# A scan tile's state and own outputs one round later, in one f32 block with the next tile's transposes; weight rounding ahead of the state copy

## Chip, cores and metric

The kernel runs on the 8 cores of one Trainium2 chip, one program per core, with no exchange between cores. The metric is the device time in microseconds of the slowest core, as the median of several executions. A profile shows one execution, on its slowest core.

## The reference

One layer of a hybrid encoder for 1024 tokens of width 1024 (16 learned meta tokens go ahead of them and are dropped at the end):

- `h = rmsnorm(x)`, and one input projection of `h` into parallel branches.
- Branch A: `y_a = a_b * conv3(a_c * a_x) * silu(a_z)`, width 512.
- Branch B: a Mamba-2 scan of width 1024 with 16 heads of 64, two groups of B and C with 128 states: causal conv of 4 taps and silu over `x`, `B`, `C`; `dt = softplus(...)`; the state decays by `exp(dt * a)` and takes up `B dt x`; the output is `C state`, plus `d_skip * x`, gated by `silu(b_z)` and normalised.
- Branch C: GLU, conv of 31 taps, layer norm, silu, gated by `silu(c_z)`, width 512.
- The concatenation goes through one output projection, an rms norm, and is added to `x`.

Everything is f32.

## The kernel before

Each core has 128 tokens of its own and does the scan's prefix of 912 tokens again, so it holds 1040 tokens. Products with weights run as three f32r products (`products`, L686; `unit`, L748; `out_tile`, L1003): weights and activations are split into a rounded part (`w_hi`, `h_hi`) and the rest (`w_lo`, `h_lo`). SP loads weight tiles of 512 KB into eight slots, ScalarE rounds each to `w_hi` (L436), VectorE subtracts to `w_lo` (L1072). The halo tiles of branches A and C (`halo_tile`, L733), the transposes and the scan run in plain f32.

Branch B's `x` has eight tiles of 128 channels (two heads each). The program is a list of rounds n = 1 to 7 written out by hand for every engine, with counting semaphores between them. In round n TensorE projects tile n in three chunks of tokens (`long_chunk`), and then works on four tiles of other branches (`GROUP[n]`: halo tiles up to round 3, units of 512 columns of the gates from round 4, eight of them in round 7). Between the chunks it handles tile n-1 of the scan:

- `turn` (L888) transposes the tile's tokens in three groups r = 0, 1, 2 (four, four and one transposes), all into the PSUM bank `bT`; each waits until VectorE has read the group before (`expand`, L1311, which scales by decay and writes `xdd`, or `xd` for the core's own tokens).
- `add_state` (L902) sums `B^T xdd` over eight token tiles into bank `bS`; an f32 matmul shows as two passes in the trace, so it has 16 of them, in two halves.
- ScalarE's `state_copy` (L577) copies the sum to SBUF.
- `own_y` (L917) makes the core's own outputs from `xd` and `state` in bank `bY` (6 passes); VectorE's `finish_y` (L1331) reads them in three operations.

On TensorE, round n has chunk 0, r = 0, chunk 1, r = 1 and the first half of the state, chunk 2, r = 2 and the second half, then the group, with `own_y` in its middle. VectorE evacuates each chunk (`evac_long`, L1107), does the scan's conv taps (`ssm_tap`), 25 conformer taps per round until they are done (`conf_some`), the `w_lo` (`split_until`), and evacuates the halo tiles. These use two PSUM banks in turn, so a halo tile waits (`short_free`) for the evacuation of the one two before it. ScalarE does the first conv tap (`first_tap`), silu over a finished tile (`silu`, L515), the gates (`quad`, L547), `w_hi` (its own `split_until`) and the state copy. On VectorE this stands at the end of every round n (shortened):

```
            evac_long(("x", n), 2)
            expand(n - 1, 2)
            split_until(x + 5)
            if n < 4:
                conf_some(10)
            for i in range(4):
                t = GROUP[n][i]
                if t[0] in HALO:
                    halo(t)
```

Behind round 7 follow the last tile's state and the 16 output tiles; ScalarE's `head_b` squares and rounds branch B's outputs, VectorE's `rest_b` makes their rest.

Of the kernel before, what the change touches and what calls it, by code (L numbers as in the profile page):

```python
# [86 lines left out]
def hybrid_mixer_kernel(nc, x_chunks, x_own, w_tiles, w_dt, params, post_g, out):  # L87
# [105 lines left out]
    bT, bS, bY = 5, 6, 7  # L193

# [229 lines left out]
    def _(eng):  # L424
# [183 lines left out]
        for n in range(1, N_B):  # L608
# [5 lines left out]
            split_until(x + 2)  # L614
# [18 lines left out]
            if n == 6:  # L633
                eng.wait_ge(cvar_done, 1)
                act(rstd[:], ps[:, bY, 0:P], ACT.Sqrt, bias=prm_col("ln_eps")).then_inc(csd_done, 1)
            first_tap(2 + n, 1, xr[n % 2], xs[n % 2])
            state_copy(n - 1)
# [45 lines left out]
    def _(eng):  # L683
# [204 lines left out]
        def turn(n, r):  # L888

            if r == 0:  # L890
                eng.wait_ge(silu_done, 3 + n)
            if n == 0 and r == 0:
                eng.wait_ge(cb_ready, 1)
            if (n, r) != (0, 0):

                eng.wait_ge(expanded, 3 * n + r)
            for i in range(4 if r < 2 else 1):
                a, w = TOK_TILES[4 * r + i]
                last = eng.transpose(ps[0:w, bT, P * i:P * (i + 1)], xs[n % 2][:, a:a + w], ident[:])  # L899
            last.then_inc(turned, 1)  # L900

        def add_state(n, half):  # L902

            eng.wait_ge(expanded, 3 * n + half + 1)
            if half == 0:
                if n:

                    eng.wait_ge(state_copied, n)
                else:
                    eng.wait_ge(ea_exp, 3)  # L910
                    eng.wait_ge(b_copied, 4)
            for m in range(4 * half, 4 * half + 4):
                last = mm(ps[:, bS, 0:P], b_tok[0:PT, n // 4, m, :], xdd[0:PT, m, :], start=(m == 0), stop=(m == NPT - 1))  # L913
            if half:
                last.then_inc(state_done, 1)

        def own_y(n):  # L917
# [4 lines left out]
            if n:  # L922
                eng.wait_ge(y_read, n)
            else:

                eng.wait_ge(ea_exp, 4)
            if n == N_B - 3:

                eng.wait_ge(csd_done, 1)
            for h in range(2):  # L930
                mm(ps[:, bY, 0:P], xd[n % 2][:, h, :], e_all[:, 2 * n + h, :], start=(h == 0), stop=(h == 1))
            mm(ps[:, bY, P:2 * P], state[:], c_own[:, n // 4, :], start=True, stop=True).then_inc(y_done, 1)

        def c_mean():

            eng.wait_ge(csum_done, 2)
            eng.wait_ge(y_read, N_B - 3)
            mm(ps[:, bY, 0:P], ones_c[:], csum[:, 0, :], start=True, stop=True).then_inc(cmean_done, 1)

        def c_var():  # L940

            eng.wait_ge(csqs_done, 2)
            mm(ps[:, bY, 0:P], ones_c[:], csq[:, 0, :], start=True, stop=True).then_inc(cvar_done, 1)
# [16 lines left out]
        for n in range(1, N_B):  # L960
# [4 lines left out]
            turn(n - 1, 0)  # L965
# [4 lines left out]
            turn(n - 1, 1)  # L970
            if n == N_B - 2:
                c_mean()
            if n == 6:
                eng.wait_ge(ga_ready, 1)
                turn_gate("ga_t", g_tok[0])
            if n > 1:
                add_state(n - 1, 0)
            else:
                broadcast_cum(3)
            long_chunk(x, 2)  # L980
            turn(n - 1, 2)
            if n == 1:
                add_state(n - 1, 0)
            add_state(n - 1, 1)
            for i, t in enumerate(GROUP[n]):
# [8 lines left out]
                if n == N_B - 1:  # L994
                    if i == 5:
                        eng.wait_ge(*short_free_after("z0"))
                        turn_gate("z0_t", g_tok[1])
                        turn(n, 0)
                    if i == 7:
                        turn(n, 1)  # L1000
# [628 lines left out]
```

## Time and profile before

| | |
|---|---|
| median of 3 runs | 264.41 us (264.38 to 265.79) |
| the profiled execution | 266.42 us |
| its span, on the slowest core (core 3) | 264.7 us |
| spans of the other cores | 261.5 to 262.9 us |
| mean granted TensorE clock, core 3 | 0.987 (others 0.993 to 0.998) |
| busy: TensorE, VectorE, ScalarE, GpSimd | 254.1, 221.2, 135.9, 18.5 us |

The span goes from the first to the last instruction of the core. PE is TensorE's matmuls, PEld its weight loads, DVE is VectorE, ACT ScalarE, POOL GpSimd, SP the engine that issues the loads. A row of the timeline has start, duration, engine, line, operation, out<-in by the program's names and shapes, and the count of merged instructions; a bracket tells idle time before it and what ended it. Matmuls overlap, so their pace is read from start to start. All rows are of core 3.

### The profile page before, as it was taken

The numbers are of one execution on the slowest core, as the hardware profiler recorded it, in microseconds if no ns is written. First come the engines' busy times: TensorE is split into PE (matmuls) and PEld (weight loads), VectorE is DVE, ScalarE is ACT, GpSimd is POOL, SyncE is SP. The second block draws the span as 40 slices with busy tenths as digits, with TensorE's granted clock in tenths as the row PEclk, the third lists the DMA queues.
The fourth block names the chain that finished last, engine by engine and source line by source line (L and its number), as shares of the span: only waits on it lengthen the run. The fifth ranks groups of instructions, "written<-read, shape, count | busy, mean of one in ns | idle before, by whom it ended". The sixth has DMA issues, their size and how long they took to land.

```text
span 264.7 us, 4390 instructions; the slowest of 8 cores (261.5 to 264.7 us)
## 1 busy us (share of the span) xinstructions
PE 254.1 (96%) x1689; PEld 237.9 (90%) x1689; DVE 221.2 (84%) x448; ACT 135.9 (51%) x199; POOL 18.5 (7%) x28
## 2 busy tenths in 40 slices
PE   7799999999999999999999999999999999999991
PEld 7697689999999999999999999998998998888881
DVE  1687993998899985898689989979998849989983
ACT  2688651782687640301212344252484467678943
POOL 3003000000000000000000000000410000012603
PEclk9989999999999999999999999999999999999997
DMA  5999522503620363055058028118107406999922
GB/s 141 290 335 340 206 82 81 162 0 106 201 91 0 92 215 95 9 189 200 0 143 245 12 84 269 46 60 260 79 4 201 194 5 185 309 284 334 297 100 79
DMA packets 11652, 39.87 MB, mean 151 GB/s; under 512 B 1264, under 2 KB 2032, under 8 KB 11632
## 3 DMA queue, kind: packets, MB, share of 16 engines
q1 hardware_dynamic: 11488, 39.54, 47.5%
q8 instruction: 13, 0.21, 0.3%
q10 hardware_dynamic: 144, 0.07, 0.2%
q14 instruction: 7, 0.06, 0.1%
HBM read 39.07 MB, written 0.52 MB: 150 GB/s over the span
## 4 chain that ended last, share of the span: by engine, by line
PE 57%; DVE 30%; issue 4%; ACT 4%; DMA 3%; SPq 1%; DVEq 0%; ACTq 0%
PE ps L694 9%; PE ps L696 9%; PE ps L695 9%; DVE w_lo L1072 9%; PE ps L744 8%; DVE y_c L1365 6%; DVE xs L1131 4%; DMA w_raw<-w_tiles 3%; PE ps L913 3%; PE ps L899 2%; PE ps L758 2%; PE ps L759 2%; PE ps L760 2%; DVE x_in L1091 2%; DVE xr L1116 2%
## 5 line engine op out<-in xcount | busy, mean ns | idle before, releaser
L694 PE MATMUL ps<-h_hi,w_hi 128*128 128x346 f32 (+3 forms) x224 | 75.2, 336 | 0.0
L696 PE MATMUL ps<-h_hi,w_lo 128*128 128x346 f32 (+3 forms) x224 | 72.9, 325 | 0.0
L695 PE MATMUL ps<-h_lo,w_hi 128*128 128x346 f32 (+3 forms) x224 | 72.7, 325 | 0.0
L1072 DVE TENSOR_TENSOR w_lo<-w_raw,w_hi 128x1024 fp32r<-128x1024 f32 x42 | 51.1, 1238 | 4.5 <-ACT w_hi L436 4.5
L694 PEld LDWEIGHTS ps<-h_hi,w_hi 128*128 128x128 f32 x224 | 42.2, 188 | 1.3 <-issue 0.6
L695 PEld LDWEIGHTS ps<-h_lo,w_hi 128*128 128x128 f32 x224 | 42.2, 188 | 0.3
L696 PEld LDWEIGHTS ps<-h_hi,w_lo 128*128 128x128 f32 x224 | 42.1, 188 | 0.4
L436 ACT ACTIVATE w_hi<-w_raw 128x1024 fp32r<-128x1024 f32 x42 | 42.0, 1046 | 0.5 <-DMA w_raw<-w_tiles 0.5
L512 ACT ACTIVATE xs<-xr,prm 128x694 f32<-128x694 f32 (+1 forms) x16 | 13.1, 820 | 52.6 <-DVE xr L1116 52.6
L744 PE MATMUL ps<-h_own,w_raw 128*128 128x130 f32 (+2 forms) x288 | 37.4, 285 | 0.0
L744 PEld LDWEIGHTS ps<-h_own,w_raw 128*128 128x128 f32 x288 | 35.8, 190 | 0.0
L1365 DVE SCALAR_TENSOR_TENSOR y_c<-u,prm,y_c 128x128 f32<-128x128 f32 x120 | 32.9, 347 | 0.0
L1131 DVE SCALAR_TENSOR_TENSOR xs<-xr,prm,xs 128x1040 f32<-128x1040 f32 x24 | 31.1, 1297 | 1.1 <-ACT xs L512 0.9
L1116 DVE TENSOR_TENSOR xr<-ps,rbc 128x346 f32<-128x346 f32 (+4 forms) x30 | 15.1, 515 | 13.2 <-PE ps L696 10.7
L517 ACT ACTIVATE xs<-xs 128x1040 f32<-128x1040 f32 x8 | 8.6, 1074 | 29.0 <-DVE xs L1131 29.0
L913 PE MATMUL ps<-xdd,b_tok 114*128 114x128 f32 x128 | 16.7, 275 | 0.0
L758 PE MATMUL ps<-w_hi,h_hi 128*128 128x512 f32 x40 | 16.4, 409 | 0.0
L913 PEld LDWEIGHTS ps<-xdd,b_tok 114*128 114x128 f32 x128 | 15.5, 192 | 0.3
L759 PE MATMUL ps<-w_lo,h_hi 128*128 128x512 f32 x40 | 15.8, 395 | 0.0
L760 PE MATMUL ps<-w_hi,h_lo 128*128 128x512 f32 x40 | 15.7, 393 | 0.0
L1080 DVE SCALAR_TENSOR_TENSOR h_lo<-x_in,prm,h_hi 128x228 fp32r<-128x228 f32 (+2 forms) x24 | 12.4, 576 | 1.6 <-ACT h_hi L445 1.4
L393 POOL TENSOR_TENSOR csum<-y_c 128x256 f32<-128x256 f32 x1 | 2.3, 2252 | 162.4 <-DVE y_c L1365 162.4
(187 smaller groups left out, 377.3 us busy)
## 6 DMA issues: line engine op xcount, KB each, us to landing
w_raw<-w_tiles SPq DMA_DIRECT2D x61, 512.0 KB, 5.1
x_in<-x_chunk SPq DMA_DIRECT2D x2, 940.0 KB, 14.7
x_in<-x_chunk SPq DMA_DIRECT2D x2, 684.0 KB, 10.7
more_raw<-w_tiles SPq DMA_DIRECT2D x2, 512.0 KB, 7.8
x_in<-x_chunk SPq DMA_DIRECT2D x4, 228.0 KB, 7.8
w_raw<-w_tiles SPq DMA_DIRECT2D x2, 256.0 KB, 8.6
pg<-post_g SPq DMA_DIRECT2D x1, 512.0 KB, 8.0
x_tm<-x_own SPq DMA_DIRECT2D x1, 512.0 KB, 8.9
```

The source lines that it names most:

```text
L436: act(halves("hi", s), halves("raw", s), ACT.Copy).then_inc(whi_done, 1)
L694: mm(dst, hi, h_hi[:, k, a:a + w], start=(k == 0), stop=False)
L695: mm(dst, hi, h_lo[:, k, a:a + w], start=False, stop=False)
L696: last = mm(dst, lo, h_hi[:, k, a:a + w], start=False, stop=(k == KD - 1))
L744: last = mm(ps[:, short_bank(tile), 0:w], w_raw[:, slot(t), k * P:(k + 1) * P], h_own[:, k, HW - w:HW], start=(k == 0), stop=(k == KD - 1))
L758: mm(dst, h_hi[:, k, PREFIX:L], hi, start=(k == 0), stop=False)
L759: mm(dst, h_hi[:, k, PREFIX:L], lo, start=False, stop=False)
L760: last = mm(dst, h_lo[:, k, PREFIX:L], hi, start=False, stop=(k == KD - 1))
L913: last = mm(ps[:, bS, 0:P], b_tok[0:PT, n // 4, m, :], xdd[0:PT, m, :], start=(m == 0), stop=(m == NPT - 1))
L1072: eng.tensor_tensor(halves("lo", s), halves("raw", s), halves("hi", s).bitcast(F32), ALU.subtract).then_inc(wlo_dve, 1)
L1131: ins = eng.scalar_tensor_tensor(dst[:], xr[b][:, k:k + L], w[:, k:k + 1], dst[:], ALU.mult, ALU.add)
L1365: ins = eng.scalar_tensor_tensor(y_c[:, i, :], src, w[:, k:k + 1], y_c[:, i, :], ALU.mult, ALU.add)
```

## The change

TensorE now handles the scan in one block behind chunk 0 of each round from 2 on: the whole state of tile n-2, all three groups of transposes of tile n-1, and the own outputs of tile n-2. The three groups go into three banks (`turned_at`): r = 0 into `bT`, r = 1 into `bS`, over the state, r = 2 into the end of `bY`. So r = 1 waits for the state copy, r = 2 for the reading of earlier outputs. Tile 0's transposes stand in round 1 between its second and third halo tile; tile 6's state and outputs and tile 7's transposes stand behind the sixth unit of round 7. VectorE's `expand` and `finish_y` move to one place behind chunk 0. ScalarE rounds up to tile x+4 (`x` being the index of the round's own tile) and then copies the state, ahead of its first tap.

```
 # ScalarE
-            split_until(x + 2)
+            split_until(x + 2 if n == 1 else x + 4)
+            if n > 1:
+                state_copy(n - 2)
...
             first_tap(2 + n, 1, xr[n % 2], xs[n % 2])
-            state_copy(n - 1)
...
         quad("z0", ACT.Silu)
+        state_copy(n - 1)
         split_until(OUT0 + 2)
         quad("z1", ACT.Silu)
         head_b(0, 4)
-        split_until(OUT0 + 5)
         state_copy(n)
         split_until(OUT0 + 6)
 # TensorE
-        def turn(n, r):
...
+        def turn(n):
+            eng.wait_ge(silu_done, 3 + n)
+            if n:
+                eng.wait_ge(expanded, 3 * n)
...
+            for r in range(3):
+                if r == 1 and n:
+                    eng.wait_ge(state_copied, n)
+                if r == 2 and n > 1:
+                    eng.wait_ge(y_read, n - 1)
...
+                for i in range(4 if r < 2 else 1):
+                    a, w = TOK_TILES[4 * r + i]
+                    last = eng.transpose(turned_at(r, w, i), xs[n % 2][:, a:a + w], ident[:])
+                last.then_inc(turned, 1)
...
             long_chunk(x, 0)
             if n == 1:
                 broadcast_cum(2)
-            turn(n - 1, 0)
+            else:
+                add_state(n - 2)
+                turn(n - 1)
+                if n == 6:
+                    c_mean()
+                own_y(n - 2)
...
             long_chunk(x, 1)
-            turn(n - 1, 1)
...
-            if n > 1:
-                add_state(n - 1, 0)
-            else:
+            if n == 1:
                 broadcast_cum(3)
             long_chunk(x, 2)
-            turn(n - 1, 2)
-            if n == 1:
-                add_state(n - 1, 0)
-            add_state(n - 1, 1)
             for i, t in enumerate(GROUP[n]):
...
-                if n == N_B - 2 and i == 0:
+                if n == 1 and i == 1:
+                    turn(0)
+                if n == 6 and i == 0:
                     c_var()
-                if i == (1 if t[0] in HALO else 3):
+                if n == N_B - 1 and i == 5:
+                    add_state(n - 1)
+                    eng.wait_ge(*short_free_after("z0"))
+                    turn_gate("z0_t", g_tok[1])
+                    turn(n)
                     own_y(n - 1)
...
         out_tile(0)
-        add_state(n, 0)
+        add_state(n)
         out_tile(1)
-        turn(n, 2)
-        add_state(n, 1)
         out_tile(2)
...
         turn_gate("z1_t", g_tok[0])
+        own_y(n)
         out_tile(3)
-        own_y(n)
 # VectorE
-            expand(n - 1, 0)
...
             conf_some(6)
+            if n > 4:
+                split_until(x + 2)
+            if n > 1:
+                expand(n - 1, 0)
+                expand(n - 1, 1)
+                finish_y(n - 2)
+                expand(n - 1, 2)
...
             evac_long(("x", n), 1)
-            expand(n - 1, 1)
...
+            conf_some(9)
             split_until(x + 4)
-            conf_some(9)
             evac_long(("x", n), 2)
-            expand(n - 1, 2)
...
-                if i == (1 if t[0] in HALO else 3):
-                    finish_y(n - 1)
+                if n == 1 and i == 1:
+                    for r in range(3):
+                        expand(0, r)
...
         expand(n, 1)
+        finish_y(n - 1)
+        expand(n, 2)
+        split_until(OUT0 + 1)
         eng.wait_ge(t_done, 3)
         gate_b(0, 4, "z0_t").then_inc(s_evac[SI["z0_t"] % 2], 1)
-        split_until(OUT0 + 3)
-        expand(n, 2)
         split_until(OUT0 + 5)
...
-        split_until(OUT0 + 10)
+        split_until(OUT0 + 11)
```

The layer norm's statistics of branch C move from the first to the third 128 columns of `bY` (`conf_stat`).

## Rows read from the trace of the kernel before

**Rows 1.** Waits over the whole span: who waited for whom, total us, times, longest.

```profile
DVE w_lo L1072 <- ACT w_hi L436: 4.5, 7, 1.4
...
PEld ps L1019 <- DVE w_lo L1072: 1.3, 4, 0.4
...
PEld ps L899 <- DVE xdd L1320: 0.4, 1, 0.4
```

**Rows 2.** VectorE's timeline near the end.

```profile
250.19 5.76 DVE L1072 TENSOR_TENSOR w_lo<-w_raw,w_hi 128x1024 fp32r<-128x1024 f32 x5
```

**Rows 3.** TensorE's timeline, round 2 behind chunk 2.

```profile
111.08 0.27 PE L899 MATMUL ps<-ident,xs 128*128 128x128 f32 x1
...
112.08 3.74 PE L744 MATMUL ps<-h_own,w_raw 128*128 128x130 f32 x32
115.66 0.61 PE L931 MATMUL ps<-e_all,xd 128*128 128x128 f32 x4
...
116.33 3.74 PE L744 MATMUL ps<-h_own,w_raw 128*128 128x130 f32 x32
```

**Rows 4.** TensorE's timeline, round 4: half a state, then chunk 2.

```profile
150.43 1.06 PE L913 MATMUL ps<-xdd,b_tok 114*128 114x128 f32 x8
151.25 0.40 PE L694 MATMUL ps<-h_hi,w_hi 128*128 128x346 f32 x1
151.48 0.32 PE L695 MATMUL ps<-h_lo,w_hi 128*128 128x346 f32 x1
```

**Rows 5.** TensorE's timeline: round 4's first unit to the end of round 5's chunk 0.

```profile
156.07 0.48 PE L758 MATMUL ps<-w_hi,h_hi 128*128 128x512 f32 x1
...
161.72 0.61 PE L931 MATMUL ps<-e_all,xd 128*128 128x128 f32 x4
...
162.31 0.41 PE L694 MATMUL ps<-h_hi,w_hi 128*128 128x348 f32 x1
...
166.22 0.60 PE L899 MATMUL ps<-ident,xs 128*114 128x128 f32 x4
```

**Rows 6.** VectorE's timeline, round 2 behind chunk 2.

```profile
111.28 0.52 DVE L1116 TENSOR_TENSOR xr<-ps,rbc 128x346 f32<-128x346 f32 x1 [1.06 <-PE ps L696]
111.72 0.28 DVE L1326 TENSOR_TENSOR xd<-ps,dt 128x128 f32<-128x128 f32 x1
111.92 1.22 DVE L1072 TENSOR_TENSOR w_lo<-w_raw,w_hi 128x1024 fp32r<-128x1024 f32 x1
113.05 2.71 DVE L1365 SCALAR_TENSOR_TENSOR y_c<-u,prm,y_c 128x128 f32<-128x128 f32 x10
115.67 0.29 DVE L1221 TENSOR_TENSOR tc<-ps,rbc 128x130 f32<-128x130 f32 x1
```

**Rows 7.** Timelines of TensorE and ScalarE, round 6: a small product and its reader.

```profile
199.42 0.38 PE L943 MATMUL ps<-csq,ones_c 128*128 128x128 f32 x2
...
199.84 0.37 ACT L635 ACTIVATE rstd<-ps,prm 128x128 f32<-128x128 f32 x1 [0.91 <-PE ps L943]
```

**Rows 8.** ScalarE's timeline, rounds 5 and 7: silu, roundings, state copy, a gate.

```profile
163.91 1.07 ACT L517 ACTIVATE xs<-xs 128x1040 f32<-128x1040 f32 x1 [1.30 <-DVE xs L1131]
...
173.63 2.94 ACT L436 ACTIVATE w_hi<-w_raw 128x1024 fp32r<-128x1024 f32 x3
...
180.48 0.26 ACT L583 ACTIVATE state<-ps 128x128 f32<-128x128 f32 x1
...
205.80 0.67 ACT L554 ACTIVATE g_tok<-ps,r_tok 128x512 f32<-128x512 f32 x1
```

**Rows 9.** VectorE's timeline, round 5: first and last row of a stretch without gaps.

```profile
174.71 2.36 DVE L1072 TENSOR_TENSOR w_lo<-w_raw,w_hi 128x1024 fp32r<-128x1024 f32 x2 [1.39 <-ACT w_hi L436]
...
181.10 3.98 DVE L1131 SCALAR_TENSOR_TENSOR xs<-xr,prm,xs 128x1040 f32<-128x1040 f32 x3
```

**Rows 10.** Windows: length, busy PE, PEld, DVE, ACT, POOL; clock; DMA share; GB/s.

```profile
8.00:12.00 4.00, 2.81 (x14) 2.06 (x14) 2.63 (x6) 2.14 (x5) 0.00 (x0) 1.00 0.95 275
12.20:15.60 3.40, 3.40 (x16) 3.40 (x17) 2.48 (x6) 2.41 (x6) 0.00 (x0) 0.50 1.03 340
```

More of the change, by code:

```diff
@@ L193, in hybrid_mixer_kernel, with turned_at @@
     bT, bS, bY = 5, 6, 7
+    y_own, y_state, conf_stat = (ps[:, bY, P * i:P * (i + 1)] for i in range(3))
+    def turned_at(r, rows, i=0, n=1):
+        a = P * i if r < 2 else HALF - P
+        return ps[0:rows, (bT, bS, bY)[r], a:a + P * n]
     def prm_col(name, j=0, n=1):
@@ L886, in c_by_b, with add_state @@
             last.then_inc(cb_done, 1)
-        def turn(n, r):
-            if r == 0:
-                eng.wait_ge(silu_done, 3 + n)
-            if n == 0 and r == 0:
-                eng.wait_ge(cb_ready, 1)
[L894 to L906, printed above, removed]
-                    eng.wait_ge(state_copied, n)
-                else:
-                    eng.wait_ge(ea_exp, 3)
-                    eng.wait_ge(b_copied, 4)
-            for m in range(4 * half, 4 * half + 4):
+        def turn(n):
[3 more added lines that the diff above has]
+            else:
+                eng.wait_ge(cb_ready, 1)
+                eng.wait_ge(ea_exp, 4)
+            for r in range(3):
+                if r == 1 and n:
+                    eng.wait_ge(state_copied, n)
+                if r == 2 and n > 1:
+                    eng.wait_ge(y_read, n - 1)
+                if r == 2 and n == N_B - 2:
+                    eng.wait_ge(csd_done, 1)
+                for i in range(4 if r < 2 else 1):
+                    a, w = TOK_TILES[4 * r + i]
+                    last = eng.transpose(turned_at(r, w, i), xs[n % 2][:, a:a + w], ident[:])
+                last.then_inc(turned, 1)
+        def add_state(n):
+            eng.wait_ge(expanded, 3 * n + 2)
+            if n:
+                eng.wait_ge(state_copied, n)
+            else:
+                eng.wait_ge(b_copied, 4)
+            for m in range(NPT):
                 last = mm(ps[:, bS, 0:P], b_tok[0:PT, n // 4, m, :], xdd[0:PT, m, :], start=(m == 0), stop=(m == NPT - 1))
-            if half:
-                last.then_inc(state_done, 1)
+            last.then_inc(state_done, 1)
         def own_y(n):
@@ L923, in own_y @@
                 eng.wait_ge(y_read, n)
[L924 to L929, printed above, removed]
             for h in range(2):
-                mm(ps[:, bY, 0:P], xd[n % 2][:, h, :], e_all[:, 2 * n + h, :], start=(h == 0), stop=(h == 1))
-            mm(ps[:, bY, P:2 * P], state[:], c_own[:, n // 4, :], start=True, stop=True).then_inc(y_done, 1)
+                mm(y_own, xd[n % 2][:, h, :], e_all[:, 2 * n + h, :], start=(h == 0), stop=(h == 1))
+            mm(y_state, state[:], c_own[:, n // 4, :], start=True, stop=True).then_inc(y_done, 1)
         def c_mean():
             eng.wait_ge(csum_done, 2)
-            eng.wait_ge(y_read, N_B - 3)
-            mm(ps[:, bY, 0:P], ones_c[:], csum[:, 0, :], start=True, stop=True).then_inc(cmean_done, 1)
+            mm(conf_stat, ones_c[:], csum[:, 0, :], start=True, stop=True).then_inc(cmean_done, 1)
         def c_var():
             eng.wait_ge(csqs_done, 2)
-            mm(ps[:, bY, 0:P], ones_c[:], csq[:, 0, :], start=True, stop=True).then_inc(cvar_done, 1)
+            eng.wait_ge(expanded, 3 * (N_B - 2))
+            mm(conf_stat, ones_c[:], csq[:, 0, :], start=True, stop=True).then_inc(cvar_done, 1)
         long_chunk(("x", 0), 0)
@@ L964, in _ @@
                 broadcast_cum(2)
-            turn(n - 1, 0)
+            else:
+                add_state(n - 2)
[3 more added lines that the diff above has]
+                own_y(n - 2)
+            if n == 6:
+                eng.wait_ge(ga_ready, 1)
+                turn_gate("ga_t", g_tok[0])
             if n == N_B - 1:
@@ L1334, in finish_y @@
             eng.wait_ge(ea_exp, n // 2 + 1)
[L1335 removed]
+            step(eng.tensor_tensor(ytmp[:], y_state, ea[:, n, :], ALU.mult))
             after()
[L1337 removed]
+            eng.tensor_tensor(ytmp[:], y_own, ytmp[:], ALU.add).then_inc(y_read, 1)
             eng.wait_ge(y_read, n + 1)
```

31 lines of the change are left out of this document (7 added, 24 removed).

## The prediction

> **What bounds the kernel now.** I read the page's shares of the engines first: TensorE is busy nearly all the time, but of a pipelined stream that says little. Then the list of waits: behind the opening TensorE waits for hardly anyone. Its weight loads wait 0.4 us once for VectorE's `xdd` (in round 6) and 1.3 us in all for `w_lo` near the end, while VectorE loses 4.5 us to ScalarE's `w_hi` [rows 1]. Then TensorE's timeline, row against row: between about 60 and 232 us each matmul starts where the one before lets it. So **TensorE's instruction stream is the bound**: work moved about on it costs nothing, a wait put into it costs its whole length, and work elsewhere counts only where TensorE comes to wait for it. Near the end VectorE runs its last five `w_lo` without a break to 255.95 us [rows 2] and is as late as TensorE.
>
> **What the change removes: switches and two waits.** No matmul goes or comes, so only the borders can pay. Leaving an f32 run: a pass takes 0.112 us (32 in 3.58 [rows 3]), eight should take 0.89 and take 0.82 [rows 4], so the last is some 0.07 short; the first f32r matmul behind it takes 0.23 [rows 4] in place of 0.16 (24 in 3.91 us [rows 5]), so 0.07 to 0.08 long. A switch nets to about 0.01 us; I allow 0.02 ahead of the 512-column units. By the code some 17 f32 runs fewer are left from round 2 to the end: **-0.2 us**, between 0 and -0.4. The wait for `xdd` goes, since the three groups of transposes now write three banks: **-0.3 us** of its 0.4 [rows 1], as a load's wait lies partly under the matmul before.
>
> **What it takes away as cover: the third halo tile of rounds 2 and 3.** This is a large term. A halo tile's PSUM bank is free when VectorE has evacuated the tile two before it. In round 2 TensorE ends chunk 2 at 111.08, spends 1.0 us on transposes and state, 3.58 on two halo tiles, 0.67 on own outputs, and begins the third tile at 116.33 [rows 3]. VectorE begins the evacuation of chunk 2 at 111.28, after waiting 1.06 us for it, then does `expand` 2 (0.20 to the next start), `w_lo` and ten conformer taps, and evacuates the first halo tile from 115.67 to 115.96 [rows 6]. TensorE finds the bank free with 0.37 us to spare. After the change the 1.0 and the 0.67 stand ahead of chunk 1, and the third tile is wanted at 111.08 + 3.58 = 114.66. VectorE saves only the 0.20: its ten taps still stand ahead of the halo loop, and it can't start earlier, as it waits for chunk 2. It ends at 115.76, TensorE goes on at about 115.81: a wait of 1.15 us. Round 3 has the same lists. **+2.3 us**; bounds 1.2, if half the taps were out of the way, and 2.6.
>
> **What it adds: state copies inside the block.** The block is: state of tile n-2 (16 passes, 1.78 us), transposes r = 0 of tile n-1 (0.44), then r = 1, which writes the state's bank and so waits for `state_copied`, then r = 2 and own outputs. All of TensorE is queued behind that wait. The nearest row for the reply: ScalarE starts at 199.84, 0.31 us after the second pass of another small product began (199.42 + 0.11 [rows 7]); the copy takes 0.26 [rows 8]; I add 0.05 for the way back, an estimate. That is 0.62 after the last state pass began, against 0.11 + 0.44 = 0.55 of TensorE's own work: **0.1 us** in each of rounds 2 and 3, where ScalarE has nothing ahead of the copy.
>
> In rounds 4 to 7 it has: silu of tile n-1, four weight tiles to round, then the copy. Place them from the round's start T. TensorE wants r = 1 at 3.91 (chunk 0 [rows 5]) + 1.78 + 0.44 = T+6.13. Silu waits for VectorE's scan taps of the round before. There VectorE waits for chunk 1, which ends 3.91 (chunk 2) + 5.65 (units, 156.07 to 161.72 [rows 5]) = 9.55 us ahead of T. Then come 0.2 and 0.44 for the evacuation [rows 6], and the nine conformer taps, three `w_lo`, an evacuation and the scan taps that today stand from 174.71 to 185.08, 0.2 of these 10.37 for an `expand` [rows 9]: 10.8 us, so the taps end at T+1.2. Silu takes 1.07, and four `w_hi` 3.92 (three in 2.94) [rows 8]: T+6.2, with the copy and the way back T+6.55. **TensorE waits 0.4 us** in rounds 5 and 6. In round 4, behind a halo round, the ten conformer taps stand ahead of the scan taps: they end about T+1.5, a wait of 0.75. In round 7 ScalarE has a gate of 0.67 [rows 8] ahead of the four tiles, but taps that end some 0.4 earlier, an estimate: 0.6. Sum of rounds 2 to 7: **+2.35 us**; bounds 0.6 (0.1 in each, as if ScalarE were always in time) and 4.
>
> The rounding moved ahead is no new work on ScalarE. No DMA is moved: SP's loads follow the tiles that free their slots, the last of the four before T, and ScalarE comes for them from T+2.3 on. `expand` and `finish_y` go to a place where VectorE runs behind TensorE, and wait little. In round 6 the conformer's mean joins the block and waits for POOL's sums; by the same count these are there just before; if not, the 4 holds it.
>
> **Round 1**, whose transposes now stand between its second and third halo tile: the wait for silu goes, but the broadcast of the last group comes ahead of the exponentials that free its bank, and the third halo tile is wanted earlier, as above. I take **+0.4 us**, between -0.3 (a wait like that for `xdd`) and one halo wait, +1.15.
>
> **The tail.** Tile 6's `finish_y`, three small operations, moves into VectorE's tail, which is full [rows 2]; ScalarE's rounding of the fourth to sixth output tile now stands behind `head_b` and the last state copy, which wait for VectorE's gate and for the state. Against that, VectorE can run ahead during TensorE's new waits. Bounds -1.3 (its waits for `w_lo` all go [rows 1]) and +1.5; I take **+0.5**, nearer to no change than either.
>
> **The sum**: -0.2 - 0.3 + 2.3 + 2.35 + 0.4 + 0.5 = **+5.05 us**. The profiled execution took 266.4 us, 2.0 above the median of 264.41: its slowest core had half the clock for 3.4 us [rows 10], which is 1.7 us of work lost. By its own time the sum gives 271.5; I carry it to the median: 264.4 + 5.05 = **269.5 us**.
>
> **Rivals.**
> *The clock falls behind a new wait.* For: in rows 10 TensorE was busy for 2.81 of 4 us, and the granted clock then stood at 0.50, the 1.2 GHz level, for 3.4 us; the halo waits are as long as the 1.2 us that were idle there. Against: nothing else in rounds 1 to 7 has such a wait today, so no row shows it there. One such fall on the core that ends last costs 1.7 us: 271.2. The Trainium skill (TensorE: Matmul & The Clock Gate, "HAM oscillation") puts the falls down to long idle gaps between bursts; by that rule waits of this length leave the clock up, and the sum stays at 269.5. The trace disagrees in so far as 1.2 us of idle time in all stood ahead of its 0.50.
> *ScalarE is in time.* If silu starts earlier than I place it, rounds 4 to 7 wait 0.1 each: 269.5 - 1.75 = 267.7. Against: the taps are chained to chunk 1's end.
> *Faster: VectorE's lost 4.5 us is the true brake.* Place: VectorE between chunk 2 and the first halo evacuation, and in the tail. With `w_hi` early it runs ahead, no halo bank is late, the tail's waits go: -0.2 - 0.3 - 1.3 + 0.6 = -1.2, 263.2 us. It decides where the halo evacuation ends within 3.6 us of chunk 2's end. Against: VectorE already waits for chunk 2 in that round [rows 6], so being ahead doesn't help it there. Half of this is no change.
>
> **How the numbers follow.** Forecast 0.58; ScalarE in time 0.14; the clock falls 0.12; faster 0.09; no change 0.07. About 0.5%, 1.3 us, is what a measurement of this kernel can tell from no change, so faster 0.09, same 0.07, slower 0.84. The range goes down by 1.1 for the halo tiles, 1.75 for the copies and 0.65 of the small terms, to 266.0, and up by one fall of the clock and 1.3 of the bounds of copies and tail, to 272.5. The fast case lies outside.
>
> **What would show it.** In the changed profile: TensorE's third halo tile of rounds 2 and 3 starting 1.1 us late, for VectorE's `tc` evacuation; TensorE waiting at the transposes for ScalarE's `state`, 0.1 in two rounds and 0.4 to 0.8 in four, with `w_hi` directly ahead of that copy; state to own outputs in one f32 run; VectorE's wait for `w_hi` mostly gone. I am wrong if the halo tiles run without a gap, or if the waits stand and the time doesn't move, which would mean that TensorE was not the bound.

## The result, and the profile after

The changed kernel takes 273.62 us in the median (272.30 to 274.36), the kernel before on the same chip 265.59: a ratio of 1.0292, 95% interval 1.0254 to 1.0329, some 7.7 us. That is slower, as forecast, but outside the range given (266.0 to 272.5). The profiled execution took 273.1 us, its span is 271.4. TensorE is busy for 94% of it, and the page shows that its clock is no cause: in every slice it is granted at the upper level (2.4 GHz). Rows of the changed kernel are of core 7, its slowest, those of the experiments of core 4.

```profile
PE 255.6 (94%) x1689; PEld 237.9 (88%) x1689; DVE 221.1 (81%) x448; ACT 136.1 (50%) x199; POOL 21.4 (8%) x28
...
PEclk9999999999999999999999999999999999999999
```

To see where the time went, cut TensorE's timeline at the first matmul of each round's chunk 0. Up to round 6 these stretches differ by no more than 0.06 us between the cores, so each is a sharper measure than the time of the whole. Medians of the eight cores, in us; of the work, 2.45 us (the first state and own outputs, 1.78 + 0.67) moved from round 1 to the part from round 7 on, and is taken out in the last two columns:

| part | before | after | new cost | forecast |
|---|---|---|---|---|
| round 1 | 24.68 | 23.14 | +0.91 | +0.4 |
| round 2 | 22.06 | 23.52 | +1.46 | +1.25 |
| round 3 | 22.02 | 23.50 | +1.48 | +1.25 |
| round 4 | 20.46 | 20.98 | +0.52 | +0.75 |
| round 5 | 20.44 | 20.98 | +0.54 | +0.4 |
| round 6 | 21.66 | 23.00 | +1.34 | +0.1 |
| round 7 to the end | 60.27 | 64.16 | +1.44 | +1.1 |
| sum | | | +7.69 | +5.25, less 0.2 for switches |

The list of waits from round 1 to the end names what filled it (who waited for whom, total us, times, longest). Against [rows 1], where TensorE waited for `w_lo` and once for `xdd` and for nobody else worth a row, there are new partners:

```profile
DVE w_lo L1071 <- ACT w_hi L443: 4.9, 4, 2.0
...
PEld ps L913 <- ACT state L590: 2.7, 6, 0.7
...
PE ps L752 <- DVE tc L1220: 2.2, 2, 1.1
...
PEld ps L1020 <- DVE w_lo L1071: 1.7, 3, 1.0
...
PEld ps L948 <- POOL csq L402: 0.8, 1, 0.8
PEld ps L775 <- ACT g_tok L561: 0.6, 1, 0.6
PEld ps L884 <- ACT ea L570: 0.6, 1, 0.6
...
PE ps L752 <- DVE sg L1220: 0.5, 1, 0.5
PEld ps L942 <- POOL csum L402: 0.5, 1, 0.5
```

A weight load's wait (PEld) lies partly under the matmul before it. What a wait costs is read from the starts of two matmuls, less the usual step; where the step ahead of the wait is an f32r one, the longer first step behind it (0.34 us for 0.23 at 512 columns) is counted in. VectorE and TensorE in round 2, timelines of the two:

```profile
110.61 0.52 DVE L1115 TENSOR_TENSOR xr<-ps,rbc 128x346 f32<-128x346 f32 x1 [0.33 <-PE ps L704]
111.05 1.22 DVE L1071 TENSOR_TENSOR w_lo<-w_raw,w_hi 128x1024 fp32r<-128x1024 f32 x1
112.18 2.71 DVE L1364 SCALAR_TENSOR_TENSOR y_c<-u,prm,y_c 128x128 f32<-128x128 f32 x10
114.81 0.29 DVE L1220 TENSOR_TENSOR tc<-ps,rbc 128x130 f32<-128x130 f32 x1
```
```profile
110.42 3.73 PE L752 MATMUL ps<-h_own,w_raw 128*128 128x130 f32 x32
115.24 1.02 PE L752 MATMUL ps<-h_own,w_raw 128*128 128x130 f32 x7 [1.09 <-DVE tc L1220]
```

The two halo tiles should end their 32 passes at 110.42 + 3.58 = 114.00 and the third start there; it starts at 115.24, 0.14 after the evacuation that lasts from 114.81 to 115.10. That is the picture of [rows 3, 6], with the cover gone: 1.24 us. Rounds 4 to 6 show the state's copy behind the four roundings, and round 6 POOL's two sums besides:

```profile
144.75 3.88 ACT L443 ACTIVATE w_hi<-w_raw 128x1024 fp32r<-128x1024 f32 x4
148.54 0.26 ACT L590 ACTIVATE state<-ps 128x128 f32<-128x128 f32 x1
```
```profile
147.99 0.60 PE L913 MATMUL ps<-ident,xs 128*114 128x128 f32 x4
148.84 0.76 PE L913 MATMUL ps<-ident,xs 128*114 128x128 f32 x5 [0.25 <-ACT state L590]
...
191.84 0.49 PE L942 MATMUL ps<-csum,ones_c 128*128 128x128 f32 x2 [0.27 <-POOL csum L402]
...
202.77 0.49 PE L948 MATMUL ps<-csq,ones_c 128*128 128x128 f32 x2 [0.32 <-POOL csq L402]
```
```profile
190.47 1.31 POOL L402 TENSOR_TENSOR csum<-csum 128x128 f32<-128x128 f32 x1
...
201.93 0.79 POOL L402 TENSOR_TENSOR csq<-csq 128x128 f32<-128x128 f32 x1
```

POOL's second addition for the mean ends at 191.78, and TensorE goes on at 191.84; that for the variance at 202.72, TensorE at 202.77. From start to start the costs are: state copy 0.41, 0.48, 0.48 and 0.60 in rounds 4 to 7, mean 0.43, variance 0.60, quad z0's gate 0.58, `w_lo` in the tail 0.81 and 0.39, and in round 1 0.49 (broadcast for `ea`) and 0.67 (third halo tile).

### The profile page after: what moved, and what is told of

It reads as the page before. It is cut to its first block, busy times and chain, and to the rows that moved or that the text cites. A ratio compares the mean times of both kernels' runs of the same rounds, so it can differ in the third digit from the quotient of the medians.

```text
span 271.4 us, 4390 instructions; the slowest of 8 cores (269.1 to 271.4 us)
## 1 busy us (share of the span) xinstructions
PE 255.6 (94%) x1689; PEld 237.9 (88%) x1689; DVE 221.1 (81%) x448; ACT 136.1 (50%) x199; POOL 21.4 (8%) x28
## 4 chain that ended last, share of the span: by engine, by line
PE 39%; DVE 37%; ACT 10%; DMA 5%; issue 4%; POOL 2%; SPq 2%; DVEq 0%; ACTq 0%
DVE w_lo L1071 10%; DVE xs L1130 8%; PE ps L702 7%; PE ps L704 7%; PE ps L703 7%; DVE y_c L1364 5%; ACT w_hi L443 5%; PE ps L752 5%; DMA x_in<-x_chunk 5%; DVE h_lo L1079 2%; DVE xr L1115 2%; PE ps L913 2%; PE ps L925 2%; DVE e_all L1299 1%; PE ps L936 1%
## 5 line engine op out<-in xcount | busy, mean ns | idle before, releaser
L702 PE MATMUL ps<-h_hi,w_hi 128*128 128x346 f32 (+3 forms) x224 | 74.4, 332 | 0.0
L1071 DVE TENSOR_TENSOR w_lo<-w_raw,w_hi 128x1024 fp32r<-128x1024 f32 x42 | 50.5, 1224 | 4.9 <-ACT w_hi L443 4.9
L1079 DVE SCALAR_TENSOR_TENSOR h_lo<-x_in,prm,h_hi 128x228 fp32r<-128x228 f32 (+2 forms) x24 | 14.4, 658 | 2.3 <-ACT h_hi L452 2.3
L925 PE MATMUL ps<-xdd,b_tok 114*128 114x128 f32 x128 | 15.6, 275 | 0.0
```

The costliest lines, as they stand in the source:

```text
L702: mm(dst, hi, h_hi[:, k, a:a + w], start=(k == 0), stop=False)
L1071: eng.tensor_tensor(halves("lo", s), halves("raw", s), halves("hi", s).bitcast(F32), ALU.subtract).then_inc(wlo_dve, 1)
L1079: eng.scalar_tensor_tensor(h_lo[:, k, a:a + w], x_in[c][:, k, :], prm_col("pre_g", k), h_hi[:, k, a:a + w].bitcast(F32), ALU.mult, ALU.sub ...
```

## The experiments

The ratio is to the kernel before, on the same chip, with its 95% interval. "From round 7 on" and the rounds are TensorE's stretches as above. The question behind the first four: does each new wait cost its own length, so that it can be taken back one by one?

**The conformer's taps behind the halo tiles (rounds 1 to 3).**

```
-            if n < 4:
-                conf_some(10)
             for i in range(4):
...
-            if n >= 4:
-                conf_some(10)
+            conf_some(10)
```

> The changed kernel with one order undone: on VectorE the ten conformer taps of rounds 1 to 3 come behind the round's four halo tiles, not ahead of them. Theory A (TensorE's stream is the bound, and each new wait costs its own length): the waits ahead of the third halo tile go, 0.67 us in round 1 and 1.25 in each of rounds 2 and 3, together 3.2; rounds 4 to 7 stay as they are; time 270.4 where the changed kernel has 273.6 (ratio to the kernel before 1.017). Theory B (VectorE is so late by now that a wait removed on TensorE comes back at its next one): 273.6, with rounds 2 and 3 shorter and the rounds behind them longer by as much.

Measured: 270.40 us, 1.0174 (1.0149 to 1.0199). Rounds 1 to 3 are 22.38, 22.20 and 22.17, down by 0.76, 1.32 and 1.33; round 4 falls by 0.32 as well, as round 3's scan taps come ahead of those ten there too and ScalarE's SiLU starts 0.6 us earlier in the round; nothing behind gets longer (64.11 from round 7 on). Four halo tiles now run as one row:

```profile
108.94 7.31 PE L752 MATMUL ps<-h_own,w_raw 128*128 128x130 f32 x64
```

Theory A holds: the wait was the taps' place, and cost what it lasted.

**The copy of the state ahead of the roundings** (the second part of the change undone).

```
-            split_until(x + 2 if n == 1 else x + 4)
+            split_until(x + 2)
             if n > 1:
                 state_copy(n - 2)
```

> The changed kernel with its second part undone: ScalarE rounds only up to the round's second weight tile ahead of the copy of the state, and the others behind it, as in the kernel before. Theory A (the state copy's waits of TensorE come from the roundings queued ahead of the copy): 0.41, 0.48, 0.48 and 0.60 us in rounds 4 to 7 fall to 0.1 each, -1.5; in round 6 TensorE then comes to the conformer's mean 0.4 earlier and waits 0.4 more for POOL, so -1.1 in all, 272.5. Theory B (those roundings are wanted early, since VectorE waits 4.9 us for them): VectorE's wait for w_hi grows by over 1 us and TensorE's waits for w_lo with it; 273.6 or slower.

Measured: 273.92 us, 1.0302 (1.0280 to 1.0325): no gain. The state's waits did go: rounds 4 and 5 fall to 20.66 and 20.59. But round 6 rises from 23.00 to 24.11: TensorE now waits 0.83 there for the mean and 1.71 for the variance. ScalarE's timeline in that round shows why: three roundings that were put off stand ahead of the square that POOL sums.

```profile
195.93 2.94 ACT L443 ACTIVATE w_hi<-w_raw 128x1024 fp32r<-128x1024 f32 x3
198.78 0.62 ACT L639 ACTIVATE csq<-y_c 128x512 f32<-128x512 f32 x1
```

So neither theory as put: A's price of the copies was right, and its sum missed the variance. VectorE's wait for `w_hi` grew by 1.0 us (4.9 to 5.9), as B said, yet TensorE's waits for `w_lo` did not grow at all.

**The conformer's mean and variance later in round 6.**

```
-                if n == 6:
-                    c_mean()
                 own_y(n - 2)
...
             long_chunk(x, 1)
+            if n == 6:
+                c_mean()
...
-                if n == 6 and i == 0:
+                if n == 6 and i == 1:
                     c_var()
```
(On ScalarE the square root moves behind `first_tap(2 + n, 1)`; the mean waits for `expanded` too.)

> The changed kernel with TensorE's two matmuls of the conformer's statistics later in round 6: the mean behind chunk 1 (not ahead of it), the variance behind the group's second unit (not its first), and ScalarE's square root behind its second first tap. Theory A (they wait for POOL's sums, 0.43 us and 0.8): round 6 shorter by 1.0 to 1.3, the others unchanged, 272.5. Theory B (a later mean makes VectorE's subtraction, POOL's second sum and the variance later, and the transposes of round 7 wait for the square root): round 6 shorter, round 7 longer by as much or more, 273.6 or slower.

Measured: 272.54 us, 1.0279 (1.0207 to 1.0351), which alone couldn't tell it from the changed kernel; the stretches can. Round 6 takes 21.86 in place of 23.00, the others are as they were (round 7 on 64.16). Theory A: POOL's sums cost 1.14 us.

**ScalarE's order in the tail.**

```
         quad("z1", ACT.Silu)
-        head_b(0, 4)
+        split_until(OUT0 + 5)
         state_copy(n)
+        head_b(0, 4)
         split_until(OUT0 + 6)
```

> The changed kernel with ScalarE's order in the tail altered: the roundings of output tiles 3 to 5 and the last state copy come ahead of the squares and y_hi of heads 0 to 3. Theory A (TensorE's wait of 0.81 us for w_lo at 251 and of 0.39 at 262 goes back to VectorE's 2.0 us wait for w_hi at 241.5 to 243.5): the first wait goes, the second may stay; the part from round 7 on 0.8 to 1.2 shorter, 272.6. Theory B (VectorE's own work in the tail, the gate, the last head and the eight remainders, sets the end, or the weights' transfers do): within 0.3 of 273.6.

Measured: 273.55 us, 1.0287 (1.0271 to 1.0304). From round 7 on the median core is 0.58 shorter (63.58), the worst not (64.34). On that core the wait at 251 is gone, and 0.45 and 1.15 us stand at 259 and 260 instead; the waits from 228 us on name the loads behind them:

```profile
ACT w_hi L443 <- DMA w_raw<-w_tiles: 3.7, 3, 1.7
...
PEld ps L1021 <- DVE w_lo L1072: 1.9, 2, 1.3
```

Nearer to B, though two cores gained 1.46 us (62.61, 62.62): the same order ends differently on different cores. By SyncE's own rows the loads of the output weights are issued some 1.4 us apart, with one hole of 5.9 us (229.6 to 235.5 in the changed kernel), at the place of the block; before, the widest was 2.8. Hence the next question: is it the block's place, or the engines' order?

**Round 7's block behind the seventh unit, alone.** `if n == N_B - 1 and i == 5:` becomes `i == 6`.

> The changed kernel with the block of round 7 (state, gate of z0, transposes, own outputs) behind the group's seventh unit, not its sixth. Theory A (the gate's transposes wait 0.58 us for ScalarE's quad z0, and the block holds back the release of weight slots, so that the loads of the last output tiles start late): the 0.58 goes, and one more slot is released ahead of the block; from round 7 on 0.6 to 1.1 shorter, 272.8. Theory B (the tail has its own bound, as the run with ScalarE's order altered there suggests, so that what is saved ahead of it is waited for in it): the 0.58 goes and the waits for w_lo grow by as much; 273.6.

Measured: 276.80 us, 1.0420 (1.0382 to 1.0458), 3 us worse than the changed kernel; from round 7 on 68.80. A miss for both theories. TensorE now stops 2.45 us ahead of the seventh unit, whose weights VectorE rounds behind the last scan taps and `y_lo`:

```profile
229.49 0.39 PE L768 MATMUL ps<-w_hi,h_lo 128*128 128x512 f32 x1
232.06 0.50 PE L766 MATMUL ps<-w_hi,h_hi 128*128 128x512 f32 x1 [2.18 <-DVE w_lo L1071]
```
```profile
227.64 2.63 DVE L1130 SCALAR_TENSOR_TENSOR xs<-xr,prm,xs 128x1040 f32<-128x1040 f32 x2
230.18 0.68 DVE L1510 TENSOR_TENSOR y_lo<-y_c,y_hi 128x512 fp32r<-128x512 f32 x1
230.79 2.35 DVE L1071 TENSOR_TENSOR w_lo<-w_raw,w_hi 128x1024 fp32r<-128x1024 f32 x2
```

So the block where the change put it covers a lateness of VectorE, which shows as soon as the block is gone from there. That is not all of the 4.64 us by which the stretch from round 7 on grew. Three cores (3, 5, 7) take 67.4 there, 3.3 more than the changed kernel; on the other five the granted clock fell to 0.50 for 3.4 us at most 1.5 us behind the wait, and they take 68.8 to 69.0. Windows of core 4 and core 3 behind the wait, with columns as in [rows 10]:

```profile
232.95:236.30 3.35, 3.35 (x15) 3.06 (x14) 0.19 (x1) 0.00 (x0) 0.00 (x0) 0.50 0.96 278
```
```profile
233.50:236.80 3.30, 3.30 (x27) 3.08 (x26) 0.64 (x1) 0.26 (x2) 0.00 (x0) 1.00 0.98 345
```

**All together, with the block behind the seventh unit.** The edits of the first three, the variance at `i == 2`, the block at `i == 6`, and in round 1 `silu(2, xs[0])` moved from ahead of the two sigmoids to behind `exps(3)`.

> The changed kernel with these together: the conformer's taps behind the halo tiles, the state's copy ahead of the roundings, the mean behind chunk 1 and the variance behind the group's third unit, round 7's block behind the seventh unit, and in round 1 ScalarE's two sigmoids ahead of, and its SiLU behind, the exponentials that the third broadcast waits for. Theory A (the sum of the new waits is all that the change cost): rounds 1 to 3 fall by 1.3, 1.3 and 1.3 us, 4 and 5 by 0.3 to 0.7, 6 by 1.5, round 7 and the tail by 0.6 to 1.2, in all 7.3 to 8.0; 265.6 to 266.3, the kernel before within 0.3%. Theory B (each engine has so little left that removed waits come back elsewhere): over 268.

Measured: 272.84 us, 1.0255 (1.0217 to 1.0294). Rounds 1 to 6 take 129.95 us in place of 135.12, as A has it; from round 7 on it is 67.76 (67.2 on the two cores whose clock stayed up), where A had a gain of 0.6 to 1.2. So A holds up to round 6, and the whole comes out as B has it. Putting all eight units ahead of the block (`i == 7`), with the last state behind the second output tile and the first output tiles rounded ahead of the block's copy and products, changes nothing:

> The kernel with all of these together, and besides all eight units of round 7 ahead of its block, the addition of the last head's state behind the second output tile, not the first, and ScalarE's and VectorE's roundings of the first output tiles ahead of the block's copy and products. Theory A (in the tail the loads of the last weight tiles are late because their slots are released late): SyncE's gap of 5.9 us between two loads of the tail goes, the waits for w_lo at the end with it, and it is 0.5 to 1.5 us below the kernel with all together, about 264.9. Theory B (the last head's chain of state, own outputs, gate and remainders then comes too late for the output tiles that need it): TensorE waits for y_lo or for the state instead, 1 us or more above the kernel with all together.

Measured: 273.00 us, 1.0261 (1.0216 to 1.0306); TensorE still waits 2.8 us ahead of the seventh unit. A miss for both: with that wait still there, the run doesn't tell what the loads cost.

**The early rounding alone, in the kernel before.** There `split_until(x + 2)` becomes `split_until(x + 2 if n == 1 else x + 4)`, and nothing else.

> The kernel before with one part of the change alone: ScalarE rounds the round's four next weight tiles ahead of its first tap (and so of the state's copy, which there comes behind the second first tap), not two. Theory A (TensorE has no wait for these in the kernel before, and the early rounding costs only where the state's copy stands right behind it): 265.6, no change within 0.3%, and VectorE's wait for w_hi (4.5 us) shorter. Theory B (VectorE's wait for w_hi is a brake): 0.5 to 1.5 us faster. Theory C (the earlier rounding delays the first tap and with it the SiLU that the transposes wait for): slower by 0.5 or more.

Measured: 265.71 us, 1.0008 (0.9984 to 1.0033). VectorE's wait for `w_hi` from 56 us on, 4.4 us on this core before, shrinks to

```profile
DVE w_lo L1072 <- ACT w_hi L436: 1.2, 3, 0.8
```

and the time stays. Of TensorE's stretches only round 6 is shorter, 21.34 for 21.66, as its wait for `xdd` is gone. Theory A; B, the faster rival of the prediction, is out: that wait was no brake beyond these 0.3 us.

**The block back behind the sixth unit.** As all together, with `i == 5`, and in round 1 the SiLU behind `split_until(x + 5)`.

> As the kernel with all together, but round 7's block stands behind the sixth unit again, as in the changed kernel, and in round 1 ScalarE's SiLU comes behind its rounding. Theory A (the 3.0 us by which round 7 and the tail got longer in the kernel with all together came from the block's new place alone): TensorE from round 1 to the end of round 6 takes 129.0 us (changed kernel 135.1, before 131.3), and from round 7 on 63.5 to 64.1 as in the changed kernel (64.1; before 60.7); about 266.5. Theory B (the engines behind TensorE fix the end of round 7, so that whatever is saved ahead of it is waited for there): from round 7 on 67, over 268.5.

Measured: 266.90 us, 1.0087 (1.0059 to 1.0115); rounds 1 to 6 129.33, from round 7 on 64.01. Theory A, within 0.4 us. From round 1 to the end 5.96 of the 7.69 us are back, by order alone (the early rounding is undone in this kernel, as in all that follow).

**Other engines' order in round 7.**

```
+            if n == 7:
+                eng.wait_ge(cnorm_done, 1)
+                for i in range(N_C):
...
             first_tap(2 + n, 0, xr[n % 2], xs[n % 2])
...
-            split_until(x + 5)
+            split_until(x + 6 if n == 7 else x + 5)
...
+        quad("z0", ACT.Silu)
         silu(2 + n, xs[n % 2])
-        quad("z0", ACT.Silu)
```

> That kernel with other engines' order in round 7 altered: ScalarE's four SiLUs of the conformer ahead of its first tap (VectorE waits 2.6 us for them), its quad z0 ahead of the last SiLU, and the rounding of the sixth unit's weights ahead of the last taps on ScalarE and VectorE. Theory A (round 7 and the tail are held by VectorE's and ScalarE's order in round 7): the wait of 0.58 us for quad z0 goes and the waits for w_lo in the tail shrink; from round 7 on 62.0 to 63.0, about 265.3. Theory B (they are held by the loads of the last weights, which the block in the midst of the units delays by 5.9 us): from round 7 on within 0.4 of the kernel without these.

Measured: 266.73 us, 1.0083 (1.0053 to 1.0113). From round 7 on 62.96, 1.05 less, of which the gate's wait is 0.95; the medians of the time don't resolve it. B, which had no more than 0.4, is out as put. What the loads hold is not settled by it: the hole between SyncE's loads got narrower by as much, from 6.2 to 5.3 us.

**The state's passes ahead of chunk 0.** On the kernel with the block behind the sixth unit:

```
+            if n > 1:
+                add_state(n - 2)
             long_chunk(x, 0)
...
-                add_state(n - 2)
                 turn(n - 1)
```

> The kernel with round 7's block behind the sixth unit, and the eight f32 passes of the state ahead of chunk 0 in rounds 2 to 7, with the transposes and own outputs behind chunk 0 as before. Theory A (a change of TensorE between f32 and f32r costs nothing, and the 0.15 us by which rounds 2 to 5 stay above those of the kernel before are the reply of the state's copy): each of these rounds 0.10 to 0.15 shorter, 0.6 to 0.9 in all. Theory B (the step after an f32 pass lasts 0.24 us where others last 0.16, so that a further change costs about 0.1 each): the reply's gain is eaten up, each round within 0.05.

Measured: 265.74 us, 1.0046 (1.0029 to 1.0063). From here on each cut lies behind a state's passes, so 1.78 us of work count to round 1 (24.09) and no longer to the part from round 7 on (62.12, or 63.90 by the earlier cut). Rounds 2 to 6 are 22.02, 22.03, 20.45, 20.46 and 21.30, each 0.13 to 0.21 less, and rounds 2 to 5 within 0.04 of the kernel before. Theory A. TensorE in round 4, from the state's passes to the block; the f32 run has no gap, and there is one more change of type than without the edit:

```profile
136.59 1.95 PE L926 MATMUL ps<-xdd,b_tok 114*128 114x128 f32 x16
138.30 0.40 PE L703 MATMUL ps<-h_hi,w_hi 128*128 128x348 f32 x1
...
142.20 1.14 PE L914 MATMUL ps<-ident,xs 128*114 128x128 f32 x9
143.18 0.61 PE L937 MATMUL ps<-e_all,xd 128*128 128x128 f32 x4
```

**Both of these**, and then two more steps in round 7 and the tail.

> The kernel with round 7's order altered and the state's f32 passes ahead of chunk 0 in rounds 2 to 7, both together. Theory A (TensorE's stream is the bound, and waits and replies add up): rounds 2 to 6 as in the kernel with the state first (106.3 us from round 2 to round 7), from round 7 on 0.9 shorter than that one's 62.3, 61.4; about 264.9, within 0.3% of the kernel before. Theory B (round 7 and the tail are bound by VectorE, ScalarE or the loads): from round 7 on 62.3 again, 265.7.

Measured: 265.50 us, 0.9990 (0.9960 to 1.0019); from round 7 on 61.14. The gains add up, and the kernel stands level with the one before; it is no longer the changed block, as the state's passes are out of it. Next the block at `i == 6` again, with `split_until(x + 5)` behind the SiLUs and `x + 7` ahead of the second first tap on ScalarE, `x + 6` ahead of the last evacuation and `x + 7` ahead of the taps on VectorE:

> The kernel with both, and round 7's block behind the seventh unit; this time the weights of the units 4 to 7 are rounded ahead, on ScalarE right behind its SiLUs and on VectorE ahead of its last three taps. Theory A (the block's place behind the seventh unit cost 3 to 4.9 us only because VectorE had put that unit's rounding behind its taps): TensorE's wait of 2.45 us ahead of the seventh unit is under 0.5, one weight slot is released ahead of the block, and from round 7 on it takes 60.6 to 61.4; 264.2 to 264.9. Theory B (VectorE's work in round 7, in whatever order, is more than TensorE's units hide): the wait comes back ahead of the block's transposes or in the tail; over 266.

Measured: 267.06 us, 1.0037 (1.0002 to 1.0071); from round 7 on 62.38, 1.24 more. The 2.45 us ahead of the seventh unit are gone, and 1.79 us for `w_lo` stand in the tail. That is B. With the edit to ScalarE's tail on top:

> That kernel, and in the tail ScalarE's roundings of the output tiles 3 to 5 and the last state copy ahead of the squares and y_hi of heads 0 to 3. Theory A (the last weights' loads now start early enough, so that TensorE's wait of 0.83 us for w_lo, which ScalarE's order causes, is a true one): that wait goes, nothing takes its place, and from round 7 on it is 0.6 to 0.9 shorter than without this; about 263.8, the first one under the kernel before. Theory B (the loads bound the end as in the first run of this edit): waits for w_lo at the last four output tiles take its place; no change.

Measured: 265.01 us, 0.9975 (0.9949 to 1.0002); from round 7 on 60.94, 1.44 less. Theory A: here the edit that alone left the time where it was pays in full. It is the fastest one, but its interval takes in 1, so it can't be called faster than the kernel before. What is left of TensorE's waits from round 1 on:

```profile
PEld ps L1024 <- DVE w_lo L1075: 1.3, 2, 0.8
PEld ps L916 <- ACT xs L524: 0.4, 1, 0.4
```

Last, one more output tile's rounding moved up: `split_until(OUT0 + 6)` becomes `OUT0 + 7` ahead of `head_b(4, 7)` and of `finish_y(n)`.

> The kernel with the tail's order altered, and the eighth output tile's weights rounded one step earlier: on ScalarE ahead of the squares and y_hi of heads 4 to 6 (it idles there for 1.9 us), on VectorE ahead of the last head's outputs and the first four remainders. Theory A (TensorE's last wait of 0.63 us for w_lo is VectorE's order alone): it goes, 0.4 to 0.6 us shorter from round 7 on, about 264.4 and 0.995 of the kernel before. Theory B (the two output tiles behind it come late by their transfers or roundings): the wait moves to those, no change.

Measured: 266.22 us, 1.0026 (0.9999 to 1.0054); from round 7 on 61.66. The wait of 0.63 goes and one of 1.47 stands at the next output tile. Theory B.

## Why the prediction was right or wrong

**The base.** The forecast of 269.5 us starts from 264.4, the median of three runs; six runs of the kernel before give 265.59. So 1.2 of the 4.1 us by which it fell short are the base. The cost itself, 7.7 us, lies inside the 8.1 from that base to the range's upper end, but 1.7 of these stood for a fall of the clock that this kernel doesn't have.

**The bound and the sign: right.** TensorE's stream is the bound in rounds 1 to 6. Each wait taken out there without making a new one (at the halo tiles, at POOL's sums) gave its length back, and with the waits out and the reply covered rounds 2 to 5 last what they did before. VectorE's wait for `w_hi` is no brake: shortened to 1.2 us alone, it moved no stretch but round 6, by 0.32 us, and not the time. The forecast that the change would take that wait away was wrong as well: 4.5 us in [rows 1], 4.9 after.

**Switches, -0.2: not seen.** Rounds 2 to 5 of the kernel with the state first have six f32 runs fewer than before (one in rounds 2 and 3, two in 4 and 5), worth 0.07 us by the forecast; the four stretches together are 0.02 shorter, which is their spread. The wait for `xdd` (0.3) is gone.

**The third halo tile, 1.15 each: right.** 1.24 measured, for the reason given.

**The copies in the block: right in mechanism, the sizes in part by luck.** Replies of 0.1 forecast in rounds 2 and 3, about 0.15 measured (what the state's early passes gave back). Rounds 4 to 7: 0.75, 0.4, 0.4, 0.6 forecast, 0.41, 0.48, 0.48, 0.60 measured. In the last three, two errors cancel: ScalarE's SiLU starts 1.45 us into rounds 5 and 6 and 1.0 into round 7, some 0.2 later than placed, but from its start to the copy's it is 4.77 us in rounds 4 to 6 where the rows added up to 4.99, as each row begins 0.1 ahead of the end of the one before. In round 4 the SiLU was placed right, at 1.5, and the second error alone is left: the wait was sized too high. The rival "ScalarE is in time" is out.

**Round 6: the step that failed.** "In round 6 the conformer's mean joins the block and waits for POOL's sums; by the same count these are there just before" put this at nothing and left the rest to the upper bound. The mean was late by 0.43 us. The matmul of the variance, which the change leaves in place, was not considered: a chain from mean to VectorE's subtraction, ScalarE's square and POOL's second sum leads to it, and it was late by 0.60, with another 0.1 lost behind these waits. Moving both gave 1.14 back. This is the largest part of the 2.6 us (7.69 less 5.05) by which the sum was short. POOL's last addition for the mean took 1.31 us in place of 0.46 (the last section has the rows). At 0.46 it would have ended at 190.93, 0.48 ahead of TensorE, which was ready at 191.41; so the count by the trace of before fails for the mean by the length of that addition. That is worked out: no run has the mean's matmul in this place with the short addition.

**Round 1: mis-sized,** +0.91 for +0.4. All three of its terms were named; the two waits came at 0.49 and 0.67 and the one removed was 0.28.

**The tail: mis-sized a little,** +1.44 for 0.6 + 0.5. The state's 0.60 was right; the gate's 0.58 was not listed. The runs show more than a size: here TensorE's stream is not the only bound. The block's place behind the sixth unit covers VectorE's rounding (behind the seventh, round 7 and the tail took 3.3 us more on the cores whose clock stayed up), and waits taken out one at a time came back further on. ScalarE's edit alone left the time where it was and was worth 1.44 us once the other order was mended. How much of it the late loads hold, beside the engines' order, was not separated.

**The clock: no fall in this kernel.** In [rows 10] it stood at the lower level behind 1.2 us of idle time in all; here TensorE idled as long at one go twice, and every slice of the page is at the upper level. The Trainium skill's "HAM oscillation" (TensorE: Matmul & The Clock Gate), by which falls come from long idle gaps and such waits leave the clock up, agrees with this trace, though not with [rows 10]. The rival was a real one all the same. In the three kernels that have the block behind the seventh unit or the eighth without that unit's earlier rounding, TensorE waited 2.45 to 2.8 us ahead of the seventh, and on 14 of the 24 cores the clock fell to 0.50 for 3.4 us within that wait or at most 1.5 us behind it. From round 1 to TensorE's last matmul no other fall to 0.50 stands in any profile of this case, with other waits of up to 1.8 us.

**Which part of the change cost it:** the early rounding alone costs nothing in the kernel before (1.0008), and without it the changed kernel is as slow (1.0302). The block is what costs, through the covers it takes away; in the changed kernel the early rounding lengthens the state's waits and shortens those for the mean and the variance by about as much.

## What to carry to other kernels

Where one engine's stream is the bound, small work between two of its steps is cover: before gathering it into one place, list for each place it leaves what the next step there waits for, and how long ago that was ready. Follow every chain that a moved step starts to its end, not only to the next engine, and reorder the queues of the other engines with it: the block cost 7.7 us with the old queues and some 2.2 (1.0083) with new ones, and the rest came back only when the state's passes left it (0.9990). All this brought the kernel level with the one before, not ahead of it. Where two engines are nearly full, as in this tail, test edits together, since one alone may only move the wait.

## What the runs showed that was not expected

A further change of TensorE from f32 to f32r and back cost nothing that the stretches show, though the first f32r matmul behind it lasts 0.24 us to the next start where others last 0.16.

POOL's addition of two 128x128 f32 tiles for the mean took 0.46 us in the profiled execution before and 1.31 after, with equal operands. VectorE's timeline beside it, after, shows a `w_lo` that begins 0.32 us ahead of POOL's addition (190.47) and ends at 191.47, 0.31 ahead of POOL's end; in the kernel before an `xdd`, which reads PSUM, stood there:

```profile
190.15 1.32 DVE L1071 TENSOR_TENSOR w_lo<-w_raw,w_hi 128x1024 fp32r<-128x1024 f32 x1
```
```profile
190.44 0.68 DVE L1320 TENSOR_TENSOR xdd<-ps,dt_dec 114x512 f32<-114x512 f32 x1
```
```profile
190.77 0.46 POOL L395 TENSOR_TENSOR csum<-csum 128x128 f32<-128x128 f32 x1
```

The addition for the variance (200.34, 1.51 us; 0.73 before) also began under such a `w_lo`. The Trainium skill (SBUF — State Buffer, "SBUF: two separate sides") has VectorE and GpSimd exclude each other on a shared pair of ports, the first to start holding it for its whole instruction, where VectorE has two SBUF inputs and GpSimd's instruction reads SBUF. The profiles agree. In all seventeen kernels, on all cores, a 128x128 addition of these sums that began under a VectorE subtraction of two SBUF tiles ended 0.31 to 0.33 us behind it, and any other took 0.45 or 0.46; of 128x256 (the variance's) the two are 0.59 to 0.60 behind it, and 0.72 to 0.75. The early rounding alone, in the kernel before, moved a `w_lo` over both additions for the variance: they went from 0.73 and 0.88 us to 0.98 and 1.32. So the 0.85 us by which the addition for the mean grew are this, which a count of POOL's work in the trace of before doesn't hold.
